# Prompt attention: VectorE copies its four pairs of transposed probabilities before the new state and the norm

## The chip, the cores and the metric

One core of a Trainium2 chip runs the whole program. The metric is the device time of one execution in microseconds (us), lower is better. The core has TensorE (PE, matmuls and transposes), VectorE (DVE), ScalarE (ACT), GpSimd (POOL) and SyncE (SP, which issues DMAs). Each runs its own instructions in order; they wait for one another through semaphores.

## The reference

One layer of a hybrid decoder: 512 prompt tokens and 8 x 8 sample tokens go through one input projection, then through gated linear attention (GLA, 4 heads) and sliding-window attention with sinks (SWA, 16 heads), an output product, and a layer of 16384 experts (PEER). The two parts that the change touches, cut:

```python
def gla_chunked(q, k, v, log_a):
    ...
    def step(s_c, inp):
        dec, ds = inp
        return dec[..., None] * s_c + ds, s_c
    ...
    return o, s_fin

def gla_output(o, r, g_norm):
    o = o * lax.rsqrt(jnp.mean(o * o, axis=-1, keepdims=True) + EPS) * g_norm.astype(jnp.float32)
    o = o.reshape(B, S, GLA_WIDTH) * jax.nn.silu(r.astype(jnp.float32))
    return o.astype(r.dtype)

def swa_prompt(q, k, v, sinks):
    ...
    s = jnp.einsum('bnqkgd,bnskd->bnkgqs', qb, kk) * (hd ** -0.5)
    p = sink_softmax(s, mask, sink)
    o = jnp.einsum('bnkgqs,bnskd->bnqkgd', p, vv)
    return o.reshape(B, S, SWA_WIDTH).astype(q.dtype)
...
    heads = jnp.concatenate([gla_output(o_gla, gr, g_gla_out), o_swa], axis=-1)
```

## The kernel before

The program is a chain of stages with a barrier between them: norm and projection, `attend` for the prompt, `attend` for the samples, `merge_heads`, the expert stages, and the final norm. The change lies in `attend` with `kind == "prompt"`. It runs four turns, one for each tile of 128 tokens; in the trace turn 0 lies at 537 to 590 us, and the stage ends at 768 us. Nothing schedules it: each engine has a hand-written `body` that lists its steps in order, and the order of the calls is the order of the instructions.

One turn does both kinds of attention. TensorE's body is: gate logits, scores of all 16 SWA heads, the GLA products (output in banks 2 and 3, the second state sum in banks 0 and 1), then

- `turn_probs` (line 1286): the probabilities of 16 heads are transposed in eight groups n = 0 to 7, two heads and four transposes a group, into banks 4 to 7 in rotation. Group n from 4 on waits until group n - 4 has been copied out (`p_ready`, one semaphore for even and one for odd groups). Each group counts up `p_turned`;
- `turn_linear` (line 1216): eight transposes of the normed GLA output. It waits for `o_gated`;
- `mix` (lines 1304 and 1305): 64 matmuls of transposed probabilities and values, after all copies (`p_ready`) and the state (`state_ready`). It counts up `mixed`.

`move_probs(eng, i, n)` (lines 690 and 692) copies one group from its bank to `probs_t`. ScalarE takes the even groups, VectorE the odd ones: 1, 3, 5 and 7, "four pairs" of heads.

VectorE's `norms` is one function: the mean squares of the GLA output (line 1029, after ScalarE's sums of squares; ScalarE takes the root of its result and then does its own copies), the new state (line 1034, four instructions), the reciprocal of the root (1039), the norm of four heads (1042), and the gate (1048), which counts up `o_gated`. After it VectorE's body calls `move_probs` for its four groups, then `gla_lo` and `swa_lo`, which store the low parts of the two outputs and so end the turn: each engine closes a turn by waiting for `gla_heads_ready`, `swa_heads_ready`, `kept` and `state_ready`.

Of the kernel before, what the change touches and what calls it, by code (L numbers as in the profile page):

```python
# [504 lines left out]
def attend(nc, c, kind):  # L505
# [24 lines left out]
    with ctx:  # L530
# [102 lines left out]
        def wait(eng, s, i, n=None):  # L633

            eng.wait_ge(s, i * per[id(s)] + (per[id(s)] if n is None else n))
# [16 lines left out]
        def tokens(i):  # L652

            return bass.ds(i * P, P) if prompt else slice(SEQ, TOKENS)
# [27 lines left out]
        def move_probs(eng, i, n):  # L682

            wait(eng, p_turned, i, n + 1)
            src = c.bank[:, P_BANK + n % 4, :].rearrange("p (a b q) -> p a b q", a=2, b=2)
            if not prompt:
                nc.scalar.activation(probs_t[:, 2 * n:2 * n + 2, :], src[:, :, 0, :], ACT.Copy)
                nc.scalar.activation(probs_old_t[:, 2 * n:2 * n + 2, :], src[0:DEC_SEQ, :, 1, :], ACT.Copy).then_inc(p_ready[n % 2], 1)
            elif n % 2:
                nc.vector.tensor_copy(probs_t[:, 2 * n:2 * n + 2, :, :], src).then_inc(p_ready[1], 1)  # L690
            else:
                nc.scalar.activation(probs_t[:, 2 * n:2 * n + 2, :, :], src, ACT.Copy).then_inc(p_ready[0], 1)

        def new_state(dve, i, h):

            wait(dve, o_ready, i)
            for b in range(NC):
                if b % (NC // 2) == 0:
                    wait(dve, grown, i, 2 * h + (1 if b == 0 else 2))
                ins = dve.scalar_tensor_tensor(out=state[:, b, h, :], in0=state[:, b, h, :], scalar=decay[:, h, b:b + 1],  # L700
                                               in1=c.bank[:, 4 + b // 2, (b % 2) * DV:(b % 2 + 1) * DV],
                                               op0=ALU.mult, op1=ALU.add)
                if b % (NC // 2) == NC // 2 - 1:
                    ins.then_inc(state_ready, 1)
# [248 lines left out]
        def _(dve):  # L953
# [24 lines left out]
            def gate_logs(i):  # L978

                wait(dve, log1_ready, i)  # L980
                dve.tensor_tensor(log_a[:, :], low[:, :], log1[:, :], ALU.subtract).then_inc(log_a_ready, 1)
# [8 lines left out]
            def linear_attention(i):  # L990

                wait(dve, exps_ready, i)
                dve.scalar_tensor_tensor(out=qg[:, :], in0=cur[0:T, Q0:Q0 + 512], scalar=DK ** -0.5, in1=eb[:, :],
                                         op0=ALU.mult, op1=ALU.mult).then_inc(gated, 1)
                dve.tensor_tensor(kg[:, :], cur[0:T, K0:K0 + 512], enb[:, :], ALU.mult).then_inc(gated, 1)
                dve.tensor_tensor(ke[:, :], cur[0:T, K0:K0 + 512], ebd[:, :], ALU.mult).then_inc(gated, 1)
                wait(dve, gated_turned, i, 1)
                q_bank = c.bank[:, 4, 0:GLA_HEADS * T].rearrange("p (h t) -> p h t", h=GLA_HEADS)
                dve.tensor_copy(qg_t[:, :, :], q_bank).then_inc(qk_ready, 1)
                for h in range(GLA_HEADS):  # L1000
                    ins = dve.tensor_copy(q_spread[:, h, :].rearrange("p (n x) -> p n x", n=NC)[:, :, 0:CL],
                                          q_bank[:, h, :].rearrange("p (n x) -> p n x", n=NC))
                ins.then_inc(qk_ready, 1)
                wait(dve, inner_ready, i)
                dve.tensor_tensor(inner[:, :, :], c.bank[0:T, 6, 0:GLA_HEADS * T].rearrange("p (h t) -> p h t", h=GLA_HEADS),
                                  inside[:, :].unsqueeze(1).broadcast_to([T, GLA_HEADS, T]), ALU.mult).then_inc(inner_masked, 1)
                if prompt:

                    wait(dve, grown, i, 1)
                    for h in range(GLA_HEADS):  # L1010
                        ins = dve.scalar_tensor_tensor(out=state[:, 1, h, :], in0=state[:, 0, h, :], scalar=decay[:, h, 0:1],
                                                       in1=c.bank[:, 4 + h // 2, (h % 2) * DV:(h % 2 + 1) * DV],
                                                       op0=ALU.mult, op1=ALU.add)
                    ins.then_inc(state_ready, 1)
                else:
                    for h in range(GLA_HEADS):
                        if h >= 2:
                            wait(dve, grown, i, 2 * (h - 1))
                        dve.tensor_tensor(k_own[:, h % 2, :, :],
                                          ke[:, h * DK:(h + 1) * DK].unsqueeze(1).broadcast_to([T, NC, DK]),  # L1020
                                          own[:, :].unsqueeze(2).broadcast_to([T, NC, DK]), ALU.mult).then_inc(k_own_ready, 1)
                        if h >= 1:
                            new_state(dve, i, h - 1)
                    new_state(dve, i, GLA_HEADS - 1)

            def norms(i):

                wait(dve, o_summed, i)
                dve.tensor_scalar(o_stat[:, 1, :], o_stat[:, 0, :], 1.0 / DV, EPS, ALU.mult, ALU.add).then_inc(o_meaned, 1)
                if prompt:  # L1030
                    wait(dve, grown, i, 2)
                    wait(dve, o_ready, i)
                    for h in range(GLA_HEADS):
                        ins = dve.scalar_tensor_tensor(out=state[:, 0, h, :], in0=state[:, 1, h, :], scalar=decay[:, h, 1:2],
                                                       in1=c.bank[:, h // 2, (h % 2) * DV:(h % 2 + 1) * DV],
                                                       op0=ALU.mult, op1=ALU.add)
                    ins.then_inc(state_ready, 1)
                wait(dve, o_rooted, i)
                dve.reciprocal(o_stat[:, 3, :], o_stat[:, 2, :]).then_inc(o_inverted, 1)
                wait(dve, o_inverted, i)  # L1040
                for h in range(GLA_HEADS):
                    dve.scalar_tensor_tensor(out=o_norm[:, h * DV:(h + 1) * DV],
                                             in0=c.bank[0:T, 2 + h // 2, (h % 2) * DV:(h % 2 + 1) * DV],
                                             scalar=o_stat[:, 3, h:h + 1], in1=g_out[0:T, :],
                                             op0=ALU.mult, op1=ALU.mult).then_inc(o_normed, 1)
                wait(dve, silu_ready, i)
                wait(dve, o_normed, i)
                dve.tensor_tensor(o_norm[:, :], o_norm[:, :], silu[:, :], ALU.mult).then_inc(o_gated, 1)

            def gla_lo(i):  # L1050

                wait(dve, gla_rounded, i)
                dve.sem_inc(c.held, 1)
                for n in range(2):
                    at = (slice(None), slice(4 * n, 4 * n + 4), tokens(i))
                    dve.tensor_tensor(c.act[LO][at], c.bank[:, O_BANK + n, 0:4 * T].rearrange("p (k t) -> p k t", k=4),
                                      c.act[HI][at].bitcast(F32), ALU.subtract).then_inc(gla_heads_ready, 1)
# [57 lines left out]
            def body(i):  # L1115
                if prompt:
                    gate_logs_in(i)
                    keys(i)
                    move_scores(i, range(NB // 2))
                    gate_logs(i)  # L1120
                    move_scores(i, range(NB // 2, NB))
                    tops(i)
                    linear_attention(i)
                    totals(i)
                    output_gates(i)
                    norms(i)
                    for n in range(1, NB // 2, 2):
                        move_probs(dve, i, n)
                    gla_lo(i)
                else:  # L1130
                    gate_logs_in(i)
                    gate_logs(i)
                    output_gates(i)
                    linear_attention(i)
                    norms(i)
                    gla_lo(i)
                    keys(i)
                    move_scores(i, range(NB))
                    tops(i)
                    totals(i)  # L1140
                swa_lo(i)

            loop(dve, body)

        @block.tensor
# [1243 lines left out]
```

## Time and profile before

| | us |
|---|---|
| median of 3 runs | 3999.44 |
| lowest, highest run | 3995.05, 3999.47 |
| the profiled execution, its own time | 3998.05 |
| its span in the profile | 3996.1 |
| prompt stage in the span | 537 to 768 |

A row of the timeline gives the start of an instruction (or of a run of like ones, as x4) in us from the span's start, its duration, engine, line, operation and operands, and in brackets how long its engine sat idle before it and what ended that. A row of the windows gives, for a stretch of the span, the busy us of each engine, the TensorE clock that was granted (1.00 is 2.4 GHz, 0.50 is 1.2 GHz) and the DMA share. A transpose is a matmul against `ident`.

### The profile page before, as it was taken

To read this page: it belongs to the slowest core of one execution; us is meant where nothing else is said; L and a number is where in the kernel's file an instruction comes from. 1 tells how busy PE (TensorE), PEld (TensorE's weight loads), DVE (VectorE), ACT (ScalarE), POOL (GpSimd) and SP (SyncE) were. 2 spreads that over 40 slices of the span, in tenths; PEclk is the share of its full clock that TensorE was granted. 3 is DMA by queue.
4 is the path that set the end of the run, shared out by engine and by line. 5 is a ranking of instruction groups with operands and counts; after the bars stand their busy time and mean duration, and the time that the engine had idled before them with its cause. 6 is when DMAs were issued, how large, how long until landed. Compare 5 with 4: busy or idle time off the path is not lost. (4 is left out here: it accounts for less than half of the span.)

```text
span 3996.1 us, 68032 instructions
## 1 busy us (share of the span) xinstructions
PE 3679.9 (92%) x26136; PEld 3597.9 (90%) x26136; DVE 2435.8 (61%) x3102; ACT 1222.5 (31%) x1291; POOL 1938.9 (49%) x1206
## 2 busy tenths in 40 slices
PE   6999957578969999999999999999999999999995
PEld 6999945358968999999999999999999999999995
DVE  5222146440032999444445888888887888888886
ACT  3111024311222444444443333233333233333322
POOL 1110133203433999988872554554454555554451
PEclk8999967668989999999999999999999999999997
DMA  4233011223312656555557888888888888888877
GB/s 164 105 115 111 25 63 39 54 85 123 142 51 94 204 198 210 201 204 204 206 198 285 308 304 313 305 312 309 315 308 294 310 319 308 306 313 302 321 287 247
DMA packets 256491, 855.49 MB, mean 214 GB/s; under 512 B 27104, under 2 KB 109792, under 8 KB 183106
## 3 DMA queue, kind: packets, MB, share of 16 engines
q1 hardware_dynamic: 183982, 546.08, 38.9%
q0 software_dynamic: 48928, 283.39, 18.4%
q10 hardware_dynamic: 23476, 24.61, 1.8%
q8 instruction: 67, 1.10, 0.1%
q14 instruction: 38, 0.31, 0.0%
HBM read 788.62 MB, written 65.31 MB: 214 GB/s over the span
## 5 line engine op out<-in xcount | busy, mean ns | idle before, releaser
L1939 POOL DMA_INDIRECT fetched<-in_v,at x256 | 526.6, 2057 | 653.0 <-DVE total L2056 593.5
L2124 PE MATMUL bank<-coef_hi,act_hi 128*128 128x320 f32 x2048 | 634.8, 310 | 13.0 <-DVE coef_lo L2043 8.3
L2056 DVE SCALAR_TENSOR_TENSOR total<-fetched,coef_s,total 128x2048 f32<-128x2048 f32 x256 | 600.6, 2346 | 71.8 <-issue 59.5
L2124 PE MATMUL bank<-coef_hi,act_lo 128*128 128x320 f32 x2048 | 633.1, 309 | 0.0
L2124 PE MATMUL bank<-coef_lo,act_hi 128*128 128x320 f32 x2048 | 633.1, 309 | 0.0
L1943 POOL DMA_INDIRECT hot_s<-hot_scratch,at x256 | 381.2, 1489 | 241.2 <-DVE coef_s L2049 164.3
L2124 PEld LDWEIGHTS bank<-coef_hi,act_hi 128*128 128x128 f32 x2048 | 385.3, 188 | 14.2 <-issue 5.8
L1991 ACT ACTIVATE hot<-bank 128x320 f32<-128x320 f32 x128 | 55.9, 437 | 1115.4 <-PE bank L108 1105.1
L108 PE MATMUL bank<-act_hi,first_hi 128*128 128x320 f32 (+1 forms) x1152 | 354.8, 308 | 34.7 <-DVEq L1389 30.3
L2124 PEld LDWEIGHTS bank<-coef_lo,act_hi 128*128 128x128 f32 x2048 | 385.4, 188 | 0.0
L1616 POOL TENSOR_SCALAR rt_first<-rt_number,picks_t 128x128 f32<-128x128 f32 x320 | 353.0, 1116 | 66.3 <-PE bank L1822 66.1
L2124 PEld LDWEIGHTS bank<-coef_hi,act_lo 128*128 128x128 f32 x2048 | 385.1, 188 | 0.0
L2032 DVE TENSOR_TENSOR act_lo<-raw_v,act_hi 128x2048 fp32r<-128x2048 f32 x128 | 293.3, 2292 | 132.9 <-ACT act_hi L1987 132.9
L108 PE MATMUL bank<-act_lo,first_hi 128*128 128x320 f32 (+1 forms) x1152 | 354.5, 308 | 0.0
L108 PE MATMUL bank<-act_hi,first_lo 128*128 128x320 f32 (+1 forms) x1152 | 354.2, 307 | 0.0
L108 PE MATMUL bank<-act_lo,other_hi 128*128 128x320 f32 (+1 forms) x1152 | 353.0, 306 | 0.0
L108 PE MATMUL bank<-act_hi,other_hi 128*128 128x320 f32 (+1 forms) x1152 | 352.9, 306 | 0.0
L108 PE MATMUL bank<-act_hi,other_lo 128*128 128x320 f32 (+1 forms) x1152 | 352.8, 306 | 0.0
L1807 PE MATMUL bank<-act_hi,first_hi 128*128 128x256 f32 x1024 | 290.6, 284 | 7.0 <-POOL first_lo L1607 4.6
L1807 PE MATMUL bank<-act_hi,other_hi 128*128 128x256 f32 x1024 | 287.9, 281 | 0.1
L1807 PE MATMUL bank<-act_hi,first_lo 128*128 128x256 f32 x1024 | 287.0, 280 | 0.0
L1807 PE MATMUL bank<-act_lo,first_hi 128*128 128x256 f32 x1024 | 287.0, 280 | 0.0
(407 smaller groups left out, 9595.5 us busy)
## 6 DMA issues: line engine op xcount, KB each, us to landing
raw_v<-in_v SPq DMA_DIRECT2D x128, 1024.0 KB, 7.1
first_raw<-in_u_t SPq DMA_DIRECT2D x107, 1024.0 KB, 5.0
other_raw<-in_u_t SPq DMA_DIRECT2D x106, 1024.0 KB, 5.3
rt_raw<-in_u_t SPq DMA_DIRECT2D x43, 1024.0 KB, 5.0
gates_scratch<-rt_space SPq DMA_DIRECT2D x5, 4096.0 KB, 12.2
gates<-gates_scratch SPq DMA_DIRECT2D x64, 320.0 KB, 7.6
proj_raw<-in_w_in SPq DMA_DIRECT2D x7, 2496.0 KB, 9.5
mh_raw<-in_w_out SPq DMA_DIRECT2D x16, 1024.0 KB, 4.9
```

Of the source, the lines that this page charges most:

```text
L108: last = pe.matmul(out, stationary(a, k), moving(b, k), start=(k == 0 and n == 0), stop=(k == KC - 1 and n == len(PASSES) - 1))
L1616: last = pool.tensor_scalar(first[:, n % 2, t, :], number[:, :], c.picks_t[:, 0, at:at + 1], c.picks_t[:, 2, at:at + 1], ALU.is_equal, ALU ...
L1807: last = pe.matmul(c.bank[:, 5 + s, 0:SPARSE], u[a][s][:, k, :], c.act[b][:, k, 0:SPARSE], start=(k == 0 and n == 0), stop=(k == KC - 1 an ...
L1939: pool.indirect_dma_start(fetched[:, k % 2, :], None, c.d.v, bass.IndirectOffsetOnAxis(ap=at[:, s, k:k + 1], axis=0)).then_inc(fetched_her ...
L1943: pool.indirect_dma_start(hot_s[:, k:k + 1], None, row_elements, bass.IndirectOffsetOnAxis(ap=at[:, s, FETCH + k:FETCH + k + 1], axis=0)). ...
L1991: act.activation(hot[:, r, :], c.bank[:, r % 2, 0:DENSE], ACT.Gelu).then_inc(hot_ready, 1)
L2032: dve.tensor_tensor(v_slot(LO, s), raw_v[:, s].rearrange("e r (a d) -> e (r a) d", d=SPARSE), v_slot(HI, s).bitcast(F32), ALU.subtract).th ...
L2056: dve.scalar_tensor_tensor(out=total[:, :], in0=fetched[:, k % 2, :], scalar=coef_s[:, k:k + 1], in1=total[:, :], op0=ALU.mult, op1=ALU.ad ...
L2124: last = pe.matmul(c.bank[:, 4 + m, 0:DENSE], v_chunk(a, q % 2, r, m), coef[z][:, r, :], start=(r == 0 and n == 0), stop=(r == ROWS - 1 an ...
```

## The change

`norms` is cut in two. Its first instruction, the mean squares, becomes `squares`; the rest stays in `norms`. In the prompt VectorE's body now calls `squares`, then its four `move_probs`, then `norms`. In the sample kind `squares` and `norms` follow one another as before. No instruction is added or removed, and no wait is changed.

```diff
--- before.py
+++ after.py
@@ -1023,10 +1023,13 @@
                             new_state(dve, i, h - 1)
                     new_state(dve, i, GLA_HEADS - 1)
 
-            def norms(i):
+            def squares(i):
 
                 wait(dve, o_summed, i)
                 dve.tensor_scalar(o_stat[:, 1, :], o_stat[:, 0, :], 1.0 / DV, EPS, ALU.mult, ALU.add).then_inc(o_meaned, 1)
+
+            def norms(i):
+
                 if prompt:
                     wait(dve, grown, i, 2)
                     wait(dve, o_ready, i)
@@ -1123,15 +1126,17 @@
                     linear_attention(i)
                     totals(i)
                     output_gates(i)
-                    norms(i)
+                    squares(i)
                     for n in range(1, NB // 2, 2):
                         move_probs(dve, i, n)
+                    norms(i)
                     gla_lo(i)
                 else:
                     gate_logs_in(i)
                     gate_logs(i)
                     output_gates(i)
                     linear_attention(i)
+                    squares(i)
                     norms(i)
                     gla_lo(i)
                     keys(i)
```

VectorE in one turn, from the mean squares (1029) on: what stands between them and the first copy (690) goes away there (1034 is the new state, 1039 to 1048 the norm and the gate):

```order
 L1029 TENSOR_SCALAR prompt_o_stat<-prompt_o_stat 128x4 [waits prompt_o_summed]
-L635 REGISTER_ALU
-L1034 SCALAR_TENSOR_TENSOR prompt_state<-prompt_state,prompt_decay,bank 128x256 [waits prompt_o_ready,prompt_grown]
-L1034 SCALAR_TENSOR_TENSOR prompt_state<-prompt_state,prompt_decay,bank 128x256 x3
-L1039 RECIPROCAL prompt_o_stat<-prompt_o_stat 128x4 [waits prompt_o_rooted]
-L1042 SCALAR_TENSOR_TENSOR prompt_o_norm<-bank,prompt_o_stat,prompt_g_out 128x256 [waits prompt_o_inverted]
-L1042 SCALAR_TENSOR_TENSOR prompt_o_norm<-bank,prompt_o_stat,prompt_g_out 128x256 x3
-L1048 TENSOR_TENSOR prompt_o_norm<-prompt_o_norm,prompt_er 128x1024 [waits prompt_o_normed,prompt_silu_ready]
 L635 ISA
 L690 COPY prompt_probs_t<-bank 128x512 [waits prompt_p_turned]
```

The copies now follow the mean squares at once, each with its own wait for TensorE's group.

VectorE after, from the third copy to the start of `gla_lo` (lines from 1034 on are numbered three higher):

```order
L635 REGISTER_ALU
L690 COPY prompt_probs_t<-bank 128x512 [waits prompt_p_turned]
L635 REGISTER_ALU
L1037 SCALAR_TENSOR_TENSOR prompt_state<-prompt_state,prompt_decay,bank 128x256 [waits prompt_o_ready,prompt_grown]
L1037 SCALAR_TENSOR_TENSOR prompt_state<-prompt_state,prompt_decay,bank 128x256 x3
L1042 RECIPROCAL prompt_o_stat<-prompt_o_stat 128x4 [waits prompt_o_rooted]
L1045 SCALAR_TENSOR_TENSOR prompt_o_norm<-bank,prompt_o_stat,prompt_g_out 128x256 [waits prompt_o_inverted]
L1045 SCALAR_TENSOR_TENSOR prompt_o_norm<-bank,prompt_o_stat,prompt_g_out 128x256 x3
L1051 TENSOR_TENSOR prompt_o_norm<-prompt_o_norm,prompt_er 128x1024 [waits prompt_o_normed,prompt_silu_ready]
L1059 ISA [waits prompt_gla_rounded]
```

New state, norm and gate stand behind all four copies; the last of them, the gate that counts up `o_gated`, used to stand ahead of the first.

TensorE at the same place, the transposes of group 7, those of the normed output, and the first matmuls of the mix, as before the change:

```order
L1286 MATMUL bank<-ident,prompt_scores 128x128 [waits prompt_p_ready_odd,prompt_weighted]
L1286 MATMUL bank<-ident,prompt_scores 128x128 x3
L1216 MATMUL bank<-ident,prompt_o_norm 128x128 [waits prompt_o_gated]
L1216 MATMUL bank<-ident,prompt_o_norm 128x128 x7
L635 REGISTER_ALU
L1304 MATMUL bank<-prompt_probs_t,prompt_v_before 64x128 [waits norm1_rooted,prompt_p_ready_even,prompt_p_ready_odd,prompt_state_ready]
L1305 MATMUL bank<-prompt_probs_t,prompt_cur 64x128
```

Nothing moves here (after, the lines are numbered five higher): the transposes of line 1216 still wait for `o_gated`, and the mix stands behind them.

## Rows read from the trace of the kernel before

**Rows 1.** Windows, prompt stage: busy us of PE, PEld, DVE, ACT, POOL; PEclk; DMA share, GB/s.

```profile
537.00:768.00 231.00, 161.94 (x861) 125.24 (x859) 133.24 (x301) 100.27 (x256) 69.87 (x48) 0.73 0.10 30
```

**Rows 2.** Timeline of VectorE, turn 0: start, duration, instruction, idle before and releaser.

```profile
572.60 1.71 DVE L1029 TENSOR_SCALAR prompt_o_stat<-prompt_o_stat 128x4 f32<-128x4 f32 x1 [1.05 <-ACT prompt_low L897]
574.22 1.64 DVE L1034 SCALAR_TENSOR_TENSOR prompt_state<-prompt_state,prompt_decay,bank 128x256 f32<-128x256 f32 x4
...
577.75 1.23 DVE L1048 TENSOR_TENSOR prompt_o_norm<-prompt_o_norm,prompt_er 128x1024 f32<-128x1024 f32 x1
578.89 1.28 DVE L690 COPY prompt_probs_t<-bank 128x512 f32<-128x512 f32 x2
580.85 0.69 DVE L690 COPY prompt_probs_t<-bank 128x512 f32<-128x512 f32 x1 [0.67 <-PE bank L1286]
582.55 0.69 DVE L690 COPY prompt_probs_t<-bank 128x512 f32<-128x512 f32 x1 [1.01 <-PE bank L1286]
```

**Rows 3.** Timeline of TensorE, turn 0, transposes and what they wait for.

```profile
570.38 1.91 PE L1286 MATMUL bank<-ident,prompt_scores 128*128 128x128 f32 x16
575.09 0.66 PE L1286 MATMUL bank<-ident,prompt_scores 128*128 128x128 f32 x4 [2.80 <-ACT prompt_probs_t L692]
579.72 2.79 PE L1286 MATMUL bank<-ident,prompt_scores 128*128 128x128 f32 x12 [3.98 <-DVE prompt_probs_t L690]
582.31 1.75 PE L1216 MATMUL bank<-ident,prompt_o_norm 128*128 128x128 f32 x8
```

**Rows 4.** Timeline of ScalarE, turn 0: its third copy, and the copy of the mixed output.

```profile
575.78 0.60 ACT L692 ACTIVATE prompt_probs_t<-bank 128x512 f32<-128x512 f32 x1 [0.26 <-PE bank L1286]
...
587.96 1.09 ACT L942 ACTIVATE act_hi<-bank 128x512 f32 x2 [2.60 <-PE bank L1305]
```

**Rows 5.** Timeline of TensorE: first work of turn 1.

```profile
591.56 0.38 PE L1155 MATMUL bank<-ident,prompt_cur 128*16 128x128 f32 x1 [3.81 <-DVE act_lo L1112]
```

**Rows 6.** Windows cut at changes of the granted clock (PEclk), turns 0 to 3.

```profile
575.10:575.80 0.70, 0.64 (x4) 0.40 (x4) 0.70 (x3) 0.44 (x2) 0.00 (x0) 1.00 1.00 140
576.94:579.70 2.76, 0.00 (x0) 0.01 (x1) 2.66 (x5) 0.00 (x0) 0.00 (x0) 0.50 0.62 261
579.72:583.74 4.02, 4.02 (x19) 4.02 (x20) 1.84 (x3) 0.60 (x1) 0.00 (x0) 0.50 0.00 0
583.78:587.80 4.02, 3.97 (x67) 3.56 (x65) 1.29 (x2) 1.09 (x2) 0.00 (x0) 1.00 0.02 4
...
639.67:645.18 5.51, 5.51 (x30) 5.18 (x32) 1.83 (x3) 1.39 (x3) 0.00 (x0) 0.50 0.00 0
...
698.12:703.20 5.08, 4.43 (x20) 4.13 (x21) 2.49 (x4) 0.60 (x1) 0.00 (x0) 0.50 0.00 0
...
757.19:761.23 4.04, 4.04 (x19) 4.04 (x20) 1.83 (x3) 0.60 (x1) 0.00 (x0) 0.50 0.00 0
```

**Rows 7.** Timeline of TensorE: the same places in turns 1 and 3.

```profile
635.30 0.66 PE L1286 MATMUL bank<-ident,prompt_scores 128*128 128x128 f32 x4 [2.34 <-ACT prompt_probs_t L692]
...
642.26 1.91 PE L1216 MATMUL bank<-ident,prompt_o_norm 128*128 128x128 f32 x8
...
752.55 0.65 PE L1286 MATMUL bank<-ident,prompt_scores 128*128 128x128 f32 x4 [2.79 <-ACT prompt_probs_t L692]
...
759.77 1.76 PE L1216 MATMUL bank<-ident,prompt_o_norm 128*128 128x128 f32 x8
```

**Rows 8.** Timeline of TensorE, turn 1: four matmuls of the mix, early and late.

```profile
644.10 0.70 PE L1304 MATMUL bank<-prompt_probs_t,prompt_v_before 128*64 128x128 f32 x4
...
646.85 0.44 PE L1304 MATMUL bank<-prompt_probs_t,prompt_v_before 128*64 128x128 f32 x4
```

**Rows 9.** Timeline, turns 1 and 2: gate sums on TensorE, then ScalarE waiting for them.

```profile
609.05 1.71 PE L1166 MATMUL bank<-prompt_ind,prompt_log_a 128*128 128x2 f32 x8
...
610.79 0.60 ACT L884 ACTIVATE prompt_eb<-bank 128x512 f32<-128x512 f32 x1 [7.26 <-PE bank L1166]
...
669.97 0.60 ACT L884 ACTIVATE prompt_eb<-bank 128x512 f32<-128x512 f32 x1 [5.81 <-PE bank L1166]
```

## The prediction

> **What bounds the kernel now.** I read the windows of the whole prompt stage first: in 231 us TensorE is busy 161.9, VectorE 133.2 (all other engines less), and the granted clock is 0.73 on average [rows 1]. No engine is full, so the stage is a chain of waits, and the timelines of the single turns have to be read. The change touches the tail of each of the four turns. In turn 0, VectorE ends the mean squares and goes on at 574.22 with new state, norm and gate without idling, ends the gate at 577.75 + 1.23 = 578.98, and only then copies its first two groups [rows 2]. TensorE has transposed groups 0 to 3 from 570.38, group 4 at 575.09, and then sits for 3.98 us until VectorE's first copy frees a bank; from 579.72 it does groups 5 to 7 and, from 582.31, the transposes of the normed output (line 1216) [rows 3]. The mix follows them on TensorE's queue. ScalarE's copy of the mixed output starts when the mix is done (587.96) [rows 4], VectorE's low part after that ends the turn, and TensorE's first work of turn 1, at 591.56, was released by it [rows 5]. So what sets a turn's length here is when the mix ends, and that is when line 1216 starts, plus how fast TensorE then runs.
>
> The windows show the second part. The clock is still 1.00 while group 4 runs, is 0.50 from 576.94, in the idle stretch, stays there for the first 4.02 us of work after it (groups 5 to 7 and line 1216), and is 1.00 for the mix [rows 6]. These are the levels 1.2 and 2.4 GHz. In turns 1 to 3 TensorE likewise worked 5.51, 4.43 and 4.04 us at 0.50 before the clock came back [rows 6].
>
> **The change, part by part.** Nothing is added or removed; four copies and four waits move ahead of 4.76 us of other VectorE work (574.22 to 578.98) [rows 2].
>
> 1. *Copies of groups 1 and 3.* Both groups have long been transposed when the mean squares end (16 transposes from 570.38, 1.91 us) [rows 3]. The copies take 1.28 us for two, 0.64 each [rows 2], and end near 575.5, hidden: TensorE cannot start group 4 before ScalarE's first copy anyway (575.09) [rows 3].
>
> 2. *TensorE's groups 5 to 7.* Their banks are now free, so they follow group 4 at once. Two groups take 582.55 - 580.85 = 1.70 at the half clock [rows 2], so 0.43 each at the full one, which is what was granted here [rows 6]. ScalarE's copy of group 4 starts 0.69 after its transposes do (575.78 - 575.09) [rows 3, 4], so group 7 is ready at P + 0.69 + 3 x 0.43 = P + 1.97, where P is the start of group 4. The 3.98 us of idle time between groups 4 and 5 goes.
>
> 3. *The new waits on VectorE.* Its last copy waits for group 7, and behind it are queued new state, norm and gate. They start at P + 1.97 + 0.64 = P + 2.61 and end 4.76 later, at P + 7.37. A copy's end reaches TensorE 0.14 later (578.89 + 0.69 to 579.72) [rows 2, 3], so line 1216 starts at P + 7.51. In turn 0 that is 582.60 against 582.31 before, 0.29 later; in turn 1 it is 642.81 against 642.26, 0.55 later; in turn 3, 760.06 against 759.77, 0.29 later [rows 3, 7]. With 0.29 for turn 2 the four give **+1.4 us**. So the wait of TensorE for the copies turns into one of the same size for the gate: the state, the norm and the four copies are one queue on VectorE in either order, and line 1216 now stands at its end. The idle stretch of about 4 us ahead of group 5 becomes one of some 5.5 (P + 1.97 to P + 7.51) ahead of line 1216.
>
> 4. *The clock after the idle stretch.* Before, 12 transposes and line 1216 stood between the idle stretch and the mix, and they bore the 4 to 5.5 us at half clock. Now line 1216 alone does, with 1.75 us [rows 3]; the rest falls on the mix. That the clock falls in the longer stretch I take from the shorter one in which it fell. How late it comes back I take from the four turns: 4.02 to 5.51 us of work, mean 4.5 [rows 6]. At half clock the mix gets half as much done (four matmuls take 0.70 instead of 0.44 us early in turn 1, where it was caught by the slow stretch) [rows 8], so each turn loses (4.5 - 1.75) / 2 = 1.38, and four lose 5.5. Turn 1 had lost some of that before: its mix began at 644.10 and ran slow to 645.18 [rows 6, 8], 1.08 / 2 = 0.5, which is taken off. **+5.0 us**, with ends of 4 x 1.13 - 0.5 = 4.0 and 4 x 1.88 - 0.5 = 7.0.
>
> What could the clock cost at the very ends? If it never fell, line 1216 would save half its 1.75 in each turn: 4 x -0.87 - 0.5 + 1.4 = -2.6. If it came back in no mix, each mix (584.06 to 587.96 with the signal, so about 3.7) would take twice as long: 4 x 3.7 - 0.5 + 1.4 = +15.7. I take the value in between because the four turns show the delay itself.
>
> 5. *Off the path.* ScalarE's copies of groups 4 and 6 only come earlier. The state that the mix waits for is ready near P + 4.3, ahead of line 1216. The copy of the normed output and its low part come with line 1216, well before the mix ends. The loads for the next turn wait for signals that don't move. The sample kind keeps its order.
>
> 6. *Carry into the next turn.* A later end shifts where in turns 1 to 3 the clock rises and falls. The size of such a shift: in turn 1 the gate sums ran slow (1.71 for eight small matmuls) and ScalarE waited 7.26 for them, in turn 2 only 5.81 [rows 9]; 1.45 a turn, 4.4 for three, of either sign. I put 0 into the sum and 4.4 into the range.
>
> Sum: +1.4 + 5.0 = +6.4. On the profiled execution's 3998.05 that is 4004.4; the median of the runs is 1.4 above that execution, so against the median it would be 4005.8. I say 4005.
>
> A rule of the Trainium skill speaks for more. In turn 0 the clock came back after 4.02 us in which TensorE had done nothing but transposes [rows 3, 6]. The Trainium skill, "TensorE: Matmul & The Clock Gate", Part 4 on the PE-mode transpose, says that the full rate does not engage for transposes. The row disagrees; by the page the clock would now come back only once the mix itself had run, and the sum would be near +10.
>
> **The rivals.**
>
> *The mix runs slow for most or all of its length.* With only line 1216 ahead of it, the return of the clock could be counted from the start of the mix: 4.02 to 5.51 us of it slow, 2.0 to 2.75 lost in each turn, +8.9 to +11.9 in all, 4007 to 4010; +15.7 if it never comes back. This is slower than before beyond measurement, and it decides as soon as a turn loses over 1.8 us. Against it stands the rise after transposes alone [rows 6]; for it, that the mix is now preceded by 1.75 us of work and not by 4.02. (This is what the page's rule above would give.) 0.13.
>
> *The clock doesn't matter much.* It returns soon enough after line 1216 begins, or doesn't fall. Then -2.6 to +2, 3995.5 to 4000. Against it: four turns, and in each over 4 us of slow work [rows 6]. 0.14.
>
> *The change does not move what it says.* Group 4 could be late, so that VectorE's last copies wait longer and line 1216 is later still; but group 4 hangs on ScalarE's first copy alone, which hangs on the mean squares, and these stay first. Or the copies gain what they cost: then +0 to +1.4, 3998 to 4000, no change. 0.06.
>
> *Faster.* The later mix keeps TensorE warm over the 3.81 us pause to the next turn [rows 5], and three turns start at full clock: 3 x -1.45 - 2.6 = -7, or somewhat more if more than the gate sums gains: 3991. It needs the cheap clock as well. 0.04.
>
> **How the numbers follow.** A measurement of this kernel can tell about 0.2%, 8 us, from no change: slower is above 4007.4, faster below 3991.4. The forecast has 0.63; with its ends and the carry it spans +1 to +13, 3999 to 4011, centred 2.4 below the bound, so of it I count 0.46 as no change and 0.17 as slower. With the rivals: slower 0.17 + 0.13 = 0.30; faster 0.02 (half of its case); same 0.68. The range that leaves out no more than 2 in 10 goes from 3997, inside the case of a harmless clock, to 4012, the end of the case of a slow mix.
>
> **What the profile after would show.** Right: the first two copies on VectorE start directly after the mean squares; groups 4 to 7 are one run of 16 transposes of about 1.9 us; TensorE then idles over 5 us, released by the gate on VectorE, not by a copy; line 1216 starts 7.4 to 7.6 after group 4; the clock is 0.50 there and well into the mix, whose sets of four take about 0.7 at first. Wrong: line 1216 more than 0.5 earlier than P + 7.51 (step 3); the clock at 1.00 at the start of the mix (step 4); ends of mix later by less than 1 us or by over 3 us a turn; or a shift of the total that does not lie between 537 and 775 us of the span.

## The result and the profile after

The changed kernel takes 4005.07 us (median of 15 runs, 4001.94 to 4008.66) against 3997.38 us (15 runs, 3992.88 to 3999.47) for the kernel before. The ratio is 1.0020 with a 95% interval of 1.0012 to 1.0028, so it is slower by 4.8 to 11.2 us, most likely 7.7. The profiled execution took 4005.82 us, its span 4003.8 against 3996.1.

The timeline of VectorE in turn 0 of the changed kernel (start, duration, instruction, idle before and releaser), which answers to [rows 2]:

```profile
574.50 1.50 DVE L1029 TENSOR_SCALAR prompt_o_stat<-prompt_o_stat 128x4 f32<-128x4 f32 x1 [1.25 <-ACT prompt_low L897]
575.92 1.27 DVE L690 COPY prompt_probs_t<-bank 128x512 f32<-128x512 f32 x2
577.92 0.69 DVE L690 COPY prompt_probs_t<-bank 128x512 f32<-128x512 f32 x1 [0.72 <-PE bank L1291]
578.79 0.69 DVE L690 COPY prompt_probs_t<-bank 128x512 f32<-128x512 f32 x1 [0.18 <-PE bank L1291]
579.40 1.65 DVE L1037 SCALAR_TENSOR_TENSOR prompt_state<-prompt_state,prompt_decay,bank 128x256 f32<-128x256 f32 x4
...
582.93 1.23 DVE L1051 TENSOR_TENSOR prompt_o_norm<-prompt_o_norm,prompt_er 128x1024 f32<-128x1024 f32 x1
```

The copies start at the end of the mean squares, two of them wait for TensorE, and the state, the norm and the gate start 3.5 us after the copies do. The timeline of TensorE, which answers to [rows 3]:

```profile
572.28 1.91 PE L1291 MATMUL bank<-ident,prompt_scores 128*128 128x128 f32 x16
576.79 1.97 PE L1291 MATMUL bank<-ident,prompt_scores 128*128 128x128 f32 x16 [2.60 <-ACT prompt_probs_t L692]
584.22 1.97 PE L1221 MATMUL bank<-ident,prompt_o_norm 128*128 128x128 f32 x8 [5.46 <-DVE prompt_o_norm L1051]
586.11 0.70 PE L1309 MATMUL bank<-prompt_probs_t,prompt_v_before 128*64 128x128 f32 x4
```

Groups 4 to 7 are one run of 16 transposes, as the change meant. But then TensorE is idle for 5.46 us until the gate, and the mix starts with sets of four matmuls of 0.70 us. ScalarE copies the mixed output 7.39 us after the norm's transposes (line 1221) began:

```profile
591.61 1.08 ACT L942 ACTIVATE act_hi<-bank 128x512 f32 x2 [4.13 <-PE bank L1310]
```

The windows of the changed kernel, cut where the granted clock (third number from the right) changes, answer to [rows 6]; the idle stretch stands first, then the slow work of turn 0 and the rest of its mix, then the slow work of turns 1 to 3:

```profile
582.50:584.20 1.70, 0.00 (x0) 0.00 (x0) 1.55 (x2) 0.00 (x0) 0.00 (x0) 0.50 0.00 0
584.22:589.26 5.04, 5.04 (x38) 4.71 (x40) 1.29 (x2) 1.09 (x2) 0.00 (x0) 0.50 0.01 3
589.30:591.30 2.00, 2.00 (x38) 1.86 (x34) 0.00 (x0) 0.00 (x0) 0.00 (x0) 1.00 0.00 0
645.98:650.70 4.72, 4.72 (x34) 4.39 (x36) 1.19 (x2) 1.09 (x2) 0.00 (x0) 0.50 0.00 0
...
707.58:712.15 4.57, 4.57 (x33) 4.24 (x35) 1.04 (x2) 1.09 (x2) 0.00 (x0) 0.50 0.00 0
768.93:773.59 4.66, 4.66 (x34) 4.33 (x36) 1.13 (x2) 1.08 (x2) 0.00 (x0) 0.50 0.00 0
```

TensorE works 4.6 to 5.0 us at half clock in each turn, and the mix, which before ran at 1.00 in three turns of four, spends 2.7 to 3.2 us of it.

The prompt stage, from its first TensorE work to its first store, takes 236.07 us before and 247.21 after in the two profiles. Split at the starts of group 4, of the transposes of the normed output ("the norm's transposes", lines 1216 and 1221) and of ScalarE's copy of the mixed output, in us for turns 0 to 3:

| piece | before | after | sum of differences |
|---|---|---|---|
| turn's first TensorE work to group 4 | 43.02, 43.74, 41.95, 41.76 | 45.16, 43.32, 43.31, 43.19 | turn 0 +2.14, turns 1 to 3 +2.37 |
| group 4 to the norm's transposes | 7.22, 6.96, 7.23, 7.22 | 7.43, 7.43, 7.42, 7.42 | +1.07 |
| the norm's transposes to the copy of the mixed output | 5.65, 6.33, 5.81, 5.66 | 7.39, 7.24, 7.16, 7.20 | +5.54 |

These sum to 11.1, the whole difference of the stage. The span grew by 7.7 only: in these two executions some 3 us came back after the two attention stages, from a cause that is not shown; single runs of one kernel differ by more than that.

### The profile page after: what moved, and what is told of

It is laid out like the page before. It is cut to its first block and busy times, and to the rows that moved or that the text cites. A ratio compares the mean times of both kernels' runs of the same rounds, so it can differ in the third digit from the quotient of the medians.

```text
span 4003.8 us, 68032 instructions
## 1 busy us (share of the span) xinstructions
PE 3681.0 (92%) x26136; PEld 3595.6 (90%) x26136; DVE 2438.4 (61%) x3102; ACT 1222.9 (31%) x1291; POOL 1934.5 (48%) x1206
```

## The experiments

Theory 1: the loss is mainly the mix run at half clock after a longer idle stretch of TensorE. Theory 2: it is the later gate on VectorE and what hangs on it, with the clock off the path. A third piece, the +2.37 in the front of turns 1 to 3, is taken up at the end.

**The idle stretch filled, in the changed kernel.**

```diff
 turn_probs(i)
+wait(pe, p_ready[0], i, 3)
+for _ in range(46):
+    pe.transpose(c.bank[:, P_BANK, 0:P], ident[:, :], ident[:, :])
 turn_linear(i)
```

> The changed kernel, and on TensorE 46 transposes of the identity into bank 4 (copied out by then, nobody reads them) between the eighth group of transposes and line 1221; at 0.107 us each they fill 4.9 of the 5.46 us of idle time there. Theory 1 (of the 7.7 us lost, about 5 are the mix run at half clock after the idle stretch): the clock stays at 1.00, line 1221 takes 0.9 instead of 1.97 us, the mix runs at full clock, ScalarE's copy of the mixed output comes 4.7 to 5.0 us after line 1221 instead of 7.2 to 7.4; four turns gain 4 x 2.3 = 9 against the changed kernel, so 0.9985 to 1.0005 of the kernel before. Theory 2 (the loss is the later gate on VectorE and what follows from it, the clock is not on the path): no change against the changed kernel, ratio 1.002.

Measured: 3998.24 us, 1.0002 of the kernel before (0.9993 to 1.0011). TensorE's timeline of turn 0 with ScalarE's copy of the mixed output, and the windows over the tails of turns 0 and 1:

```profile
577.91 5.18 PE L1334 MATMUL bank<-ident 128*128 128x128 f32 x46
583.53 1.09 PE L1221 MATMUL bank<-ident,prompt_o_norm 128*128 128x128 f32 x8 [0.44 <-DVE prompt_o_norm L1051]
584.55 0.45 PE L1309 MATMUL bank<-prompt_probs_t,prompt_v_before 128*64 128x128 f32 x4
588.52 1.08 ACT L942 ACTIVATE act_hi<-bank 128x512 f32 x2 [2.60 <-PE bank L1310]
```

```profile
583.55:588.40 4.85, 4.77 (x72) 4.36 (x72) 1.29 (x2) 1.08 (x2) 0.00 (x0) 1.00 0.00 0
634.20:646.40 12.20, 11.73 (x134) 11.08 (x134) 7.58 (x15) 2.67 (x5) 0.00 (x0) 1.00 0.27 86
```

The gate is as late as in the changed kernel (the norm's transposes start 7.43 us after group 4), yet the copy of the mixed output comes 4.99 us after them in every turn, not 7.2 to 7.4. That is 9.0 us in the four tails of this execution from the clock alone, as theory 1 had it, and the loss against the kernel before is gone. Theory 2, which had 1.002, falls as an account of the whole. The medians moved by less, 6.8 us (4005.07 to 3998.24). The profiled execution took 3993.41, 4.8 below its kernel's median, and the eleven executions spread from 3990.67 to 4003.36, so the trace may show more than the filling gives on average; what the clock did in the other executions is not known.

**The idle stretch filled, in the kernel before.**

```diff
 for n in range(NB // 2):
     ...
+    if prompt and n == 5:
+        wait(pe, p_ready[0], i, 2)
+        for _ in range(32):
+            pe.transpose(c.bank[:, P_BANK + 2, 0:P], ident[:, :], ident[:, :])
     if n >= 4:
         wait(pe, p_ready[n % 2], i, (n - 4) // 2 + 1)
```

> The kernel before, and on TensorE 32 transposes of the identity into bank 6 between groups 4 and 5, 3.4 of the 3.95 us of idle time there. Theory 1: groups 5 to 7 take 1.3 instead of 2.6 us, line 1216 0.9 instead of 1.75, the mix starts 2.1 us earlier in each turn and turn 1 saves another 0.5: -9 us, ratio 0.9977. Theory 2: the copies of groups 5 and 7 on VectorE set the pace, ratio 1.000. Against the kernel before, the difference between this run and a_after_warm is then the price of the order alone with the clock out of it: theory 1 gives 4 x 1.5 = 6 us.

Measured: 3992.51 us, 0.9988 (0.9979 to 0.9997). TensorE's timeline, turn 0:

```profile
576.81 0.66 PE L1290 MATMUL bank<-ident,prompt_scores 128*128 128x128 f32 x4 [2.49 <-ACT prompt_probs_t L692]
577.30 3.71 PE L1283 MATMUL bank<-ident 128*128 128x128 f32 x32
581.36 1.53 PE L1290 MATMUL bank<-ident,prompt_scores 128*128 128x128 f32 x12 [0.34 <-DVE prompt_probs_t L690]
582.72 1.04 PE L1216 MATMUL bank<-ident,prompt_o_norm 128*128 128x128 f32 x8
```

In turns 0, 1 and 3 the norm's transposes start 5.9 us after group 4 (7.0 to 7.2 before) and the copy of the mixed output 4.9 later (5.7 to 6.3 before). Turn 2 is the exception: there the clock had fallen in the 2.34 us ahead of group 4 already, and a third of the filling ran slow, and the norm's transposes start 6.90 us after group 4. That took 1.0 us from the gain: the four tails gain 7.7 us in this execution, where 9 was expected. The medians gain 5.5, and the ratio's interval leaves out both expectations (0.9977 and 1.000); where the other 2 us stay is not shown. With the clock nearly out of both kernels, the price of the order is 3998.24 - 3992.51 = 5.7 us between the medians and 5.3 us between the four tails of the two traces, where 6 was expected: with a warm TensorE (one at full clock) the order of before is the better one too.

**Half of the change**: copies of groups 1 and 3 ahead of the state, 5 and 7 behind the gate.

```diff
-for n in range(1, NB // 2, 2):
+for n in (1, 3):
     move_probs(dve, i, n)
 norms(i)
+for n in (5, 7):
+    move_probs(dve, i, n)
 gla_lo(i)
```

> Half of the change: VectorE copies groups 1 and 3 after the mean squares, then does the new state, the norm and the gate, then copies groups 5 and 7. Both theories: the gate no longer waits for groups 5 to 7, line 1216 starts 5.3 us after group 4 instead of 7.2 (before) or 7.4 (changed). Theory 1: the idle stretch is 3.3 us, the clock falls or not depending on where the stretch lies, and where it falls the mix begins slow as in the changed kernel (1.4 lost of the 1.9 gained): -2 to -4 us against the kernel before, ratio 0.9990 to 0.9995, and where it does not fall up to -10. Theory 2: the full 4 x 1.9 = 7.6 us are gained, ratio 0.998, whatever the clock does.

Measured: 3991.85 us, 0.9983 (0.9974 to 0.9992). TensorE's timeline and the windows of the tail, turn 0:

```profile
577.75 1.97 PE L1293 MATMUL bank<-ident,prompt_scores 128*128 128x128 f32 x16 [2.34 <-ACT prompt_probs_t L692]
582.80 1.09 PE L1223 MATMUL bank<-ident,prompt_o_norm 128*128 128x128 f32 x8 [3.09 <-DVE prompt_o_norm L1051]
584.04 0.70 PE L1311 MATMUL bank<-prompt_probs_t,prompt_v_before 128*64 128x128 f32 x4
```

```profile
579.80:582.70 2.90, 0.00 (x0) 0.00 (x0) 2.80 (x6) 0.11 (x1) 0.00 (x0) 1.00 0.50 212
582.80:583.82 1.02, 1.02 (x8) 0.86 (x8) 1.02 (x2) 0.00 (x0) 0.00 (x0) 1.00 0.00 0
583.90:587.20 3.30, 3.16 (x30) 3.19 (x32) 1.33 (x3) 1.09 (x2) 0.00 (x0) 0.50 0.03 5
```

The ratio speaks for theory 2 (0.998; theory 1 had 0.9990 to 0.9995, and up to -10 us without a fall of the clock), but it can't part them, because 0.9990 lies in its interval too; the pieces can: the norm's transposes come 2.1 us earlier, but the copy of the mixed output 6.6 to 6.85 us after them, 1 us later than before in three turns. The tails gain 4.9 us and not the 8 of the earlier gate. So the first two copies are worth moving, and the two that wait for TensorE are not.

**The same half, with the stretch filled** (26 transposes ahead of `turn_linear`, written as in the first experiment).

> The half change (copies of groups 1 and 3 ahead of the state, 5 and 7 behind the gate) with 26 transposes of the identity into bank 4 between the eighth group and line 1221, 2.8 of 3.1 us of idle time. Theory 1: line 1221 5.1 us after group 4, 1.1 long, the mixed output copied 5.0 us after its start instead of 6.6 to 6.85: 1.7 us a turn, 7 us below the half change alone, ratio 0.9966. Theory 2 (only the gate's place counts): the same as the half change alone, 0.9983.

Measured: 3989.39 us, 0.9975 (0.9966 to 0.9985), and 5.18 us from the norm's transposes to the copy of the mixed output in all four turns. Turn 0 on TensorE and ScalarE:

```profile
578.97 3.00 PE L1336 MATMUL bank<-ident 128*128 128x128 f32 x26
582.30 1.09 PE L1223 MATMUL bank<-ident,prompt_o_norm 128*128 128x128 f32 x8 [0.33 <-DVE prompt_o_norm L1051]
587.48 1.09 ACT L942 ACTIVATE act_hi<-bank 128x512 f32 x2 [2.79 <-PE bank L1312]
```

The 5.18 is near theory 1's 5.0 and far from the 6.6 to 6.85 of the half change alone. The ratio parts nothing: 0.9966 lies at one end of its interval, and theory 2's 0.9983 lies in it. Against the half change the tails gain 6.1 us in the traces, but the ratios only 3 us (0.9983 to 0.9975) where 7 was expected; here too the profiled execution (3983.90) lies 5.5 below its kernel's median.

**No copies on VectorE.**

```diff
-elif n % 2:
-    nc.vector.tensor_copy(probs_t[:, 2 * n:2 * n + 2, :, :], src).then_inc(p_ready[1], 1)
 else:
-    nc.scalar.activation(probs_t[:, 2 * n:2 * n + 2, :, :], src, ACT.Copy).then_inc(p_ready[0], 1)
+    nc.scalar.activation(probs_t[:, 2 * n:2 * n + 2, :, :], src, ACT.Copy).then_inc(p_ready[n % 2], 1)
```

ScalarE's `probs` calls it for every n, and VectorE's body for none.

> The kernel before, with all eight groups copied by ScalarE and none by VectorE. Nothing stands between norm and gate, and groups 4 to 7 don't wait for VectorE: ScalarE's copies at 0.5 each let group 7 end near P + 2.0 (P is the start of group 4), the gate ends at P + 3.9, line 1216 starts near P + 4.0 instead of 7.2, after an idle stretch of 2 us. Theory 1: the clock did not fall in the 2.8 us stretch ahead of group 4, so it stays at 1.00 and line 1216 and the mix run at full clock: 4.0 us a turn, -16 us, ratio 0.996. Theory 2: the gate comes 3.2 us earlier, -13 us, ratio 0.9968, with no help from the clock; the two are told apart here only by the durations of line 1216 and of the mix.

Measured: 3979.03 us, 0.9956 (0.9943 to 0.9970), the best version here. TensorE's timeline in turns 0 and 2, ScalarE's of turn 0 with the windows:

```profile
577.58 3.57 PE L1281 MATMUL bank<-ident,prompt_scores 128*128 128x128 f32 x16 [2.34 <-ACT prompt_probs_t L690]
580.99 1.09 PE L1211 MATMUL bank<-ident,prompt_o_norm 128*128 128x128 f32 x8
...
687.48 2.18 PE L1281 MATMUL bank<-ident,prompt_scores 128*128 128x128 f32 x16 [2.34 <-ACT prompt_probs_t L690]
691.38 1.09 PE L1211 MATMUL bank<-ident,prompt_o_norm 128*128 128x128 f32 x8 [1.73 <-DVE prompt_o_norm L1045]
```

```profile
576.94 3.23 ACT L690 ACTIVATE prompt_probs_t<-bank 128x512 f32<-128x512 f32 x6
...
585.99 1.08 ACT L939 ACTIVATE act_hi<-bank 128x512 f32 x2 [2.60 <-PE bank L1300]
```

```profile
577.60:580.85 3.25, 3.25 (x16) 3.25 (x16) 3.11 (x7) 2.89 (x6) 0.00 (x0) 0.50 0.74 295
580.99:585.80 4.81, 4.79 (x74) 4.38 (x72) 1.29 (x2) 1.72 (x4) 0.00 (x0) 1.00 0.02 5
```

The norm's transposes start 3.2 to 3.9 us after group 4 and the mixed output is copied 5.0 us after them in every turn, at full clock. Of the 18.0 us that the four tails gain in this execution, 14.5 come from the earlier start of the norm's transposes and 3.5 from the shorter piece behind them; the ratio's interval holds both theories (0.996 and 0.9968). The expectation missed one thing: in turns 0 and 1 the clock was at 0.50 during groups 4 to 7 (3.57 us for 16, against 2.18 in turn 2), after an idle stretch of only 2.34 us.

**The stretch filled in part** (20 transposes, not 46, in the changed kernel).

> The changed kernel with 20 transposes of the identity, not 46, directly behind the eighth group: 2.1 of the 5.46 us are filled, 3.3 us stay idle ahead of line 1221, as long as in the half change without filling. If what counts is the idle stretch that is left: the mixed output is copied 6.6 to 6.9 us after line 1221 as there, not 5.0 as with 46 and not 7.2 as with none. If any work in the gap is enough: 5.0 in all turns. One look at the trace is enough to tell.

Measured, one execution of 3995.60 us: 6.66, 4.99, 7.65 and 4.99 us from the norm's transposes to the copy of the mixed output. TensorE's rows of turns 1 and 2, and windows of the same two:

```profile
645.12 1.09 PE L1221 MATMUL bank<-ident,prompt_o_norm 128*128 128x128 f32 x8 [3.28 <-DVE prompt_o_norm L1051]
...
702.95 1.33 PE L1221 MATMUL bank<-ident,prompt_o_norm 128*128 128x128 f32 x5 [3.28 <-DVE prompt_o_norm L1051]
```

```profile
645.12:649.90 4.78, 4.78 (x72) 4.37 (x72) 1.29 (x2) 1.09 (x2) 0.00 (x0) 1.00 0.00 0
702.95:708.50 5.55, 5.55 (x42) 5.22 (x44) 1.29 (x2) 1.08 (x2) 0.00 (x0) 0.50 0.00 0
```

Both expectations miss. With the same 3.28 us of idle time the clock fell in turns 0 and 2 and not in 1 and 3. So the length of the stretch alone does not tell whether it falls; in the changed kernel only filling nearly all of it made all four turns warm, in the one execution traced. What else decides it stays open.

**The front of the turns.** The kernels as they are, profiled again.

> The changed kernel as it is, beside the other runs on one chip. Both theories: 1.0012 to 1.0028 of the kernel before. Theory 1 (late clock): ScalarE's copy of the mixed output again 7.1 to 7.4 us after line 1221 in all four turns, the clock at 0.50 at the start of each mix. The time from a turn's first TensorE work to its group 4 (43.2 to 45.2 in the changed kernel, 41.8 to 43.7 in the kernel before) is where another execution may differ by 1 to 2 us a turn without any change of code; if it is again above 43.2 in turns 1 to 3, that part belongs to the change as well.

> The kernel before, unchanged, for a second profiled execution. In question is the stage outside the tail: in the two profiles of the changed kernel, the time from a turn's first TensorE work to group 4 is 43.2 to 43.3 in turns 1 to 3, in the one profile of the kernel before 43.7, 42.0 and 41.8. If the change carries into the next turn: the kernel before stays below, at a mean near 42.5, and its turns take 58 to 60.6 us against 61.5. If that difference is one execution's luck: a mean near 43.3 here too, and a stage 2 to 3 us longer than the 236.1 of the first profile.

> The kernel before, a third profiled execution, for the same question: carry says a mean near 42.5 for turns 1 to 3 and a stage near 236; luck says values anywhere from 41.8 to 43.8 and a stage of 234 to 240.

Measured: the changed kernel 4004.55 us, 1.0016 (1.0006 to 1.0026), with the mixed output copied 7.13 to 7.17 us after the norm's transposes in all four turns, as expected; the kernel before 3996.88 and 3997.78 in one run each. The time from a turn's first TensorE work to group 4, turns 0 to 3:

| execution | turn 0 | turn 1 | turn 2 | turn 3 | stage |
|---|---|---|---|---|---|
| before, first profile | 43.02 | 43.74 | 41.95 | 41.76 | 236.07 |
| before, second | 45.42 | 43.75 | 41.89 | 41.79 | 238.77 |
| before, third | 43.44 | 43.75 | 41.92 | 41.79 | 236.66 |
| changed, first | 45.16 | 43.32 | 43.31 | 43.19 | 247.21 |
| changed, second | 43.78 | 43.30 | 43.30 | 43.16 | 245.35 |

Turn 0 is luck, 43.0 to 45.4 with the same code. Turns 1 to 3 are not: they repeat to 0.1 us within a kernel, and their sums are 127.4 to 127.5 us in the kernel before and 129.8 in the changed one. So the carry is real, against the second reading of the last two runs. ScalarE's wait for the gate sums, in groups by line over 590 to 740 us (busy, mean ns, idle before it), first of the kernel before, then of the changed one:

```profile
L884 ACT ACTIVATE prompt_eb<-bank 128x512 f32<-128x512 f32 x3 | 1.8, 597 | 18.6 <-PE bank L1166 18.6
```

```profile
L884 ACT ACTIVATE prompt_eb<-bank 128x512 f32<-128x512 f32 x3 | 1.8, 597 | 21.8 <-PE bank L1171 21.8
```

and turn by turn in the changed kernel:

```profile
614.33 0.60 ACT L884 ACTIVATE prompt_eb<-bank 128x512 f32<-128x512 f32 x1 [7.42 <-PE bank L1171]
...
675.94 0.60 ACT L884 ACTIVATE prompt_eb<-bank 128x512 f32<-128x512 f32 x1 [7.26 <-PE bank L1171]
...
737.29 0.60 ACT L884 ACTIVATE prompt_eb<-bank 128x512 f32<-128x512 f32 x1 [7.10 <-PE bank L1171]
```

Before, only turn 1 waited that long and turn 2 waited 5.81 [rows 9]; now all three do, because work ahead of the wait falls into a slow stretch of the clock in each turn. In turn 1 of the changed kernel it is not the eight small matmuls of [rows 9] but the two long ones ahead of them:

```profile
609.93 2.08 PE L1168 MATMUL bank<-prompt_log_a,prompt_tri 128*128 128x512 f32 x2 [2.47 <-DVE prompt_st L1089]
611.80 1.71 PE L1169 MATMUL bank<-prompt_log_a,prompt_suf 128*128 128x512 f32 x2
613.35 0.95 PE L1171 MATMUL bank<-prompt_ind,prompt_log_a 128*128 128x2 f32 x8
```

That is +3.2, of which the rest of the front gives about 0.8 back. In the changed kernel with the stretch filled these waits are 5.82, 5.81 and 5.59, and with the slow mix the long waits went. But a mix at full clock does not always take them away: in the half change with the stretch filled no mix ran slow, and the waits are 7.31, 5.82 and 7.40, the fronts of turns 1 to 3 129.1 us in sum. What decides where the slow stretch of the front lies is not shown.

## Why the prediction was right

The time lies at the forecast (4005), and the change lies where it was looked for, with one step left short. That the two agree to 0.1 us is partly luck: the forecast started from a median of 3999.44, which over more runs is 3997.38, and the change that it added, 5.6 us, measured 7.7.

1. *Copies 1 and 3 hidden, groups 4 to 7 in one run*: right; 16 transposes in 1.97 us.
2. *The new waits on VectorE and the later gate* (P + 7.51, +1.4 in sum): right; P + 7.42 or 7.43 in every turn, +1.07. It is 0.08 a turn less because a signal took 0.06 and not 0.14 to reach TensorE (gate end 584.16, next work 584.22).
3. *The clock* (+5.0, ends 4.0 and 7.0): right; +5.54 in the first profiles (4.8 to 5.5 over all pairs of executions), the slow work 4.6 to 5.0 us a turn where 4.0 to 5.5 was taken from the kernel before. The filled stretch shows that it is the clock: the same order without it loses nothing. The price of the order alone, which the sum put at 1.4 in a cold kernel, is 5 to 6 between the two warm kernels; in the kernel before the slow transposes of groups 5 to 7 hid most of it.
4. *Carry into the next turn*: this is the step that was mis-sized. It had 0 in the sum and 4.4 in the range "of either sign". It is +2.4 and repeats, through the wait whose size was put down (1.45 a turn; ScalarE's wait for the gate sums), though what runs slow ahead of that wait is now other work. The sum of the terms is then +9.0 and not +6.4 within the stage; the measured 7.7 with its interval of 4.8 to 11.2 holds both, so the medians can't tell them apart.

The rivals: the mix ran slow for 2.7 to 3.2 us, over half of its 5.1 to 5.3 us, but not for the 4.0 to 5.5 us of the rival of a slow mix, and no turn lost over 1.8 us from the norm's transposes to the copy (1.74 at most, 7.39 against 5.65). So that one stayed away, and with it what the rule on transposes of the Trainium skill ("TensorE: Matmul & The Clock Gate", Part 4) would have given. In the kernel without copies on VectorE, turn 0, the clock came back at 580.9 after 3.3 us of nothing but transposes; the measurement decides against the rule here. The harmless clock and the faster case did not come.

## What to carry to other kernels

Copies that free a bank for another engine look urgent, but where they wait for that engine in turn, everything behind them on their own queue waits too: move ahead only the ones that are ready (here two of four: 6 us faster, where moving all four was 8 slower), or give them to an engine with time (19 us faster). When a change lengthens an idle stretch of TensorE, price the work after it at half clock, and look at how much work stands between the stretch and the long product. Filling the stretch with transposes that nobody reads is a cheap test of that, and here a gain of its own, though a smaller one in the medians than in the traces.

## What the runs showed of the hardware

- In one execution the clock fell in an idle stretch of 3.28 us in one turn, 1.4 us after it in another, and not in the other two; in one of 2.34 us it fell in turns 0 and 1 of the kernel without copies on VectorE and not in turns 2 and 3. The fall can also come after work has begun again: in the half change it came 1.1 us into the norm's transposes.
- With transposes of the identity in the idle stretch the clock stayed at 1.00: 46 of them in 5.18 us, together with the 24 real ones around them, through all four tails of the traced execution.
- This loop repeats: the fronts of turns 1 to 3 of three executions of the kernel before agree within 0.1 us a turn though turn 0 differs by 2.4.
